# One engine loop over all eight expert jobs, and SBUF buffers at multiples of 512 bytes, in a two-layer MoE encoder

**Trace summary.** The page is one execution under the profiler, slowest core; times in us unless marked ns, Lnnn a source line. Parts: engine busy times, 40 slices in busy tenths (PEclk is TensorE's granted clock), DMA queues, the critical chain, the costliest instruction groups (busy, mean ns, idle before and its releaser), DMA issues.

```text
span 1652.2 us, 19534 instructions
## 1 busy us (share of the span) xinstructions
PE 1563.5 (95%) x7406; PEld 1288.8 (78%) x7407; DVE 1161.9 (70%) x889; ACT 978.8 (59%) x833; POOL 102.8 (6%) x75
## 2 busy tenths in 40 slices
PE   7989999999797999999997999999999999998995
PEld 7867888887576887888886887888888888887884
DVE  4765554456855887544443888888888888887885
ACT  4474433335654776433333776777777777776774
POOL 2600000000001201000001001001001001000000
PEclk9999999999996999999998999999999999999997
DMA  9924655554323999555555999999999999999993
GB/s 306 304 78 130 202 180 183 197 180 154 115 66 114 354 371 369 182 178 181 196 183 175 329 364 361 357 372 354 379 376 356 380 374 362 380 364 324 373 356 136
DMA packets 221783, 441.90 MB, mean 267 GB/s; under 512 B 10536, under 2 KB 10696, under 8 KB 221712
## 3 DMA queue, kind: packets, MB, share of 16 engines
q1 hardware_dynamic: 214752, 428.44, 73.9%
q0 software_dynamic: 6960, 12.45, 2.8%
HBM read 442.09 MB, written 10.53 MB: 274 GB/s over the span
## 4 chain that ended last, share of the span: by engine, by line
PE 90%; DVE 5%; ACT 2%; issue 1%; DMA 1%; ACTq 0%; POOL 0%; SPq 0%; POOLq 0%; DVEq 0%
PE ps L1165 27%; PE ps L1167 27%; PE ps L1166 27%; PE ps L1513 1%; DVE w_lo L802 1%; PE ps L1347 1%; PE ps L1349 1%; PE ps L1348 1%; PE ps L1265 1%; ACT w_hi L515 1%; PE ps L1302 1%; PE ps L1279 1%; DVE sc L921 1%; DVE sc L905 1%; DVE h L862 0%
## 5 line engine op out<-in xcount | busy, mean ns | idle before, releaser
L802 DVE TENSOR_TENSOR w_lo<-raw,w_hi 128x2048 fp32r<-128x2048 f32 x403 | 933.7, 2320 | 337.5 <-ACT w_hi L515 335.3
L515 ACT ACTIVATE w_hi<-raw 128x2048 fp32r<-128x2048 f32 x403 | 771.5, 1915 | 333.8 <-PE ps L1167 320.3
L1165 PE MATMUL ps<-w_hi,act_hi 128*128 128x512 f32 x1376 | 545.7, 397 | 27.4 <-issue 13.0
L1167 PE MATMUL ps<-w_hi,act_lo 128*128 128x512 f32 x1376 | 539.7, 392 | 0.0
L1166 PE MATMUL ps<-w_lo,act_hi 128*128 128x512 f32 x1376 | 539.7, 392 | 0.0
L1165 PEld LDWEIGHTS ps<-w_hi,act_hi 128*128 128x128 f32 x1376 | 260.6, 189 | 86.0 <-issue 20.1
L1167 PEld LDWEIGHTS ps<-w_hi,act_lo 128*128 128x128 f32 x1376 | 260.2, 189 | 55.8
L1166 PEld LDWEIGHTS ps<-w_lo,act_hi 128*128 128x128 f32 x1376 | 260.7, 189 | 52.9
L1165 PE MATMUL ps<-w_hi,hT_hi 128*128 128x512 f32 x616 | 246.1, 400 | 0.0
L1167 PE MATMUL ps<-w_hi,hT_lo 128*128 128x512 f32 x616 | 244.1, 396 | 0.0
L1166 PE MATMUL ps<-w_lo,hT_hi 128*128 128x512 f32 x616 | 244.0, 396 | 0.0
(11 more groups left out here) (167 smaller groups left out, 887.9 us busy)
## 6 DMA issues: line engine op xcount, KB each, us to landing
raw<-in_moe_w_gate SPq DMA_DIRECT2D x112, 1024.0 KB, 7.1
raw<-in_moe_w_up SPq DMA_DIRECT2D x112, 1024.0 KB, 7.2
raw<-in_moe_w_down SPq DMA_DIRECT2D x112, 1024.0 KB, 6.8
raw<-in_ffn_w_gate SPq DMA_DIRECT2D x14, 1024.0 KB, 5.1
raw<-in_ffn_w_up SPq DMA_DIRECT2D x14, 1024.0 KB, 5.1
raw<-in_ffn_w_down SPq DMA_DIRECT2D x14, 1024.0 KB, 5.0
raw<-in_na_w_qkv SPq DMA_DIRECT2D x12, 1024.0 KB, 14.5
raw<-in_gqa_w_qkv SPq DMA_DIRECT2D x6, 1024.0 KB, 5.1
```

Source lines behind the costliest of these rows:

```text
L515: act.activation(w_hi[:, n % SPLIT], raw[:, n % RAW], ACT.Copy).then_inc(hi_ready, 1)
L802: dve.tensor_tensor(w_lo[:, n % SPLIT], raw[:, n % RAW], w_hi[:, n % SPLIT].bitcast(F32), ALU.subtract).then_inc(lo_ready, 1)
L1165: pe.matmul(out, hi, wh, start=start, stop=False)
L1167: return pe.matmul(out, lo, wh, start=False, stop=stop)
```

**Old kernel.**

- time, median of 3 runs: 1657.01 us (1654.56 to 1657.1)
- profiled execution, its own time: 1654.04 us
- its span: 1652.2 us
- TensorE (PE) busy: 1563.5 us, 95% of the span
- VectorE (DVE), ScalarE (ACT) busy: 1161.9 us (70%), 978.8 us (59%)
- DMA, mean over the span: 267 GB/s
- stretch 1264 to 1384 us (inside a run of narrow jobs): PE busy 120.00 of 120.00 us, granted clock 1.00, DMA 371 GB/s
- last 20 us (1632 to 1652): PE busy 0.29 us

**Reference program.**

```python
# x: (1, 256, 1024) f32. Layer 0: neighbourhood attention + dense SwiGLU (D_FF = 3584).
# Layer 1: grouped-query attention + top-2-of-8 expert SwiGLU:
def moe_swiglu(h, w_router, w_gate, w_up, w_down):
    ht = h.reshape(B * S, D)
    logits = (ht @ w_router).astype(jnp.float32)
    top_vals, top_idx = lax.top_k(logits, TOP_K)
    gates = jax.nn.softmax(top_vals, axis=-1)
    gate_full = jnp.sum(jax.nn.one_hot(top_idx, N_EXPERTS, dtype=jnp.float32) * gates[..., None], axis=1)
    y = jnp.zeros((B * S, D), jnp.float32)
    for e in range(N_EXPERTS):
        y = y + gate_full[:, e:e + 1] * swiglu(ht, w_gate[e], w_up[e], w_down[e]).astype(jnp.float32)
    return y
# around each part: h = h + rmsnorm(part(rmsnorm(h, g)), g')
```

**Change tried.** There is one loop, over all eight jobs, so each engine has one copy of the code of a narrow and of a wide job. What the first and last jobs did apart is made uniform: job 0's second tile of rows, where that job is wide, comes by an indirect DMA and transposes; and every job, the last too, turns "the next job's" rows and splits three pieces of "the next job". After the last job these work on rows fetched once more and on data left in the raw buffers, and nobody uses the result. Semaphore counts are shifted so that job 0 needs no exception. GpSimd tells ScalarE through one semaphore that the output rows are free. Besides, an unused tensor of 384 bytes stands ahead of all buffers, the constants grow from 984 to 1024 columns, and a gap of 256 bytes stands after the small tensors, so that the buffers start at multiples of 512 bytes.

```diff
-C_ALL = C_ROW + T * TOP_K * 4
+C_END = C_ROW + T * TOP_K * 4
+C_ALL = 8 * P
+LEAD, GAP = 96, 64
...
+        ctx.enter_context(nc.sbuf_tensor("lead", [P, LEAD], F32))
         raw = sb("raw", [P, RAW, PK, COLS])
...
+        ctx.enter_context(nc.sbuf_tensor("gap", [P, GAP], F32))
         junk = sb("junk", [P, D], mybir.dt.bfloat16)
...
         def all_jobs(eng, wide_job, narrow_job):
 
-            by_width(eng, 0, wide_job, narrow_job)
-            with eng.Fori(1, E - 1) as j:
+            with eng.Fori(0, E) as j:
                 by_width(eng, j, wide_job, narrow_job)
-            by_width(eng, E - 1, wide_job, narrow_job)
...
+            for i in range(SPLIT):
+
+                sp.wait_ge(lo_ready, (E - 1) * FFN_PIECES + J0 + FFN_PIECES + i - RAW + 1)
+                sp.sem_inc(landed[(J0 + i) % RAW], 16)
...
-            for t in range(T):
-                fetch(1, t)
+            fetch(0, 1)
+            fetch(1, 0)
+            pool.wait_ge(x2_turned, 2)
+            pool.wait_ge(x_rows_in[1], 16)
+            fetch(1, 1)
             for j in range(E):
-                if j + 2 < E:
+                if j > 0:
+                    for t in range(T):
+                        pool.wait_ge(y_stored[t], 16 * j)
+                pool.sem_inc(y_emptied, 1)
+                if j + 2 <= E:
                     pool.wait_ge(x_turned, 2 * (j + 2))
-                    fetch(j + 2, 0)
-                pool.wait_ge(y_kept, 2 * (j + 1))
+                    fetch(min(j + 2, E - 1), 0)
+                pool.wait_ge(y_kept, 2 * (j + 2))
                 for t in range(T):
                     store(j, t)
...
                 split_until(J0 + FFN_PIECES, j)
-                if not is_last(j):
-                    keep_turned_rows(j + 1)
-                    split_piece(J0, j + 1)
-                    split_piece(J0 + 1, j + 1)
+                keep_turned_rows(j + 1)
+                split_piece(J0, j + 1)
+                split_piece(J0 + 1, j + 1)
                 act.wait_ge(gate_ready, j + 1)
-                y_free(j, 0)
+                act.wait_ge(y_emptied, j + 1)
                 act.wait_ge(piece_used, j * FFN_PIECES + (J0 + FFN_PIECES - 1))
                 keep_y(j, 0, slice(0, COLS), slice(4, 5))
-                if not is_last(j):
-                    split_piece(J0 + 2, j + 1)
+                split_piece(J0 + 2, j + 1)
                 act.wait_ge(piece_used, j * FFN_PIECES + (J0 + FFN_PIECES))
                 keep_y(j, 0, slice(COLS, D), slice(5, 6))
...
-                if not is_last(j):
-                    next_rows(j + 1, (6, 7))
+                next_rows(j + 1, (6, 7))
                 pe.wait_ge(fj["hT"], j * STEPS + STEPS)
```

More of the change, by code:

```diff
@@ L80, in constants @@
     c[:, C_SLOT:C_SLOT + E] = SEQ * np.arange(E)
-    row = c[:, C_ROW:].reshape(P, T, TOP_K, 4)
+    row = c[:, C_ROW:C_END].reshape(P, T, TOP_K, 4)
     token = np.arange(T)[None, :] * P + np.arange(P)[:, None]
@@ L238, in encoder_kernel @@
             sem("rows_known"))
+        y_emptied = sem("y_emptied")
         gate_ready, y_kept, y_stored = sem("gate_ready"), sem("y_kept"), [sem("y_stored_0"), sem("y_stored_1")]
@@ L256, in outputs @@
             return dst, src
[L259 to L263, removed]
         def by_width(eng, j, wide_job, narrow_job):
@@ L389, in _ @@
                 sp.wait_ge(y_last_stored[i], 16)
+                sp.wait_ge(x_rows_in[i], 16 * E)
             for t in range(T):
@@ L459, in _ @@
             pool.wait_ge(table_blank, 16)
-            payload = cst[:, C_ROW:C_ALL].rearrange("p (t k c) -> p t k c", t=T, k=TOP_K)
+            payload = cst[:, C_ROW:C_END].rearrange("p (t k c) -> p t k c", t=T, k=TOP_K)
             for t in range(T):
@@ L500, in _ @@
                     pool.wait_ge(x2_turned, 2 * (j + 2))
-                    pool.wait_ge(x_rows_in[1], 16 * (j + 1))
+                    pool.wait_ge(x_rows_in[1], 16 * (j + 2))
                     fetch(j + 2, 1)
@@ L727, in keep_y @@
                                scale=gate_now[:, t:t + 1]).then_inc(y_kept, 1)
-            def y_free(j, t):
-                if not is_first(j):
-                    act.wait_ge(y_stored[t], 16 * j)
             def narrow_job(j):
@@ L762, in wide_job @@
                 swiglu_both_tiles(J0, fj, j)
-                if not is_last(j):
-                    keep_turned_rows(j + 1, 1)
-                    split_piece(J0, j + 1)
-                    split_piece(J0 + 1, j + 1)
+                keep_turned_rows(j + 1, 1)
+                split_piece(J0, j + 1)
+                split_piece(J0 + 1, j + 1)
                 act.wait_ge(gate_ready, j + 1)
+                act.wait_ge(y_emptied, j + 1)
                 act.wait_ge(piece_used, j * FFN_PIECES + (J0 + FFN_PIECES))
                 for t in range(T):
-                    y_free(j, t)
                     keep_y(j, t, slice(0, D), slice(4 + 2 * t, 6 + 2 * t))
-                if not is_last(j):
-                    split_piece(J0 + 2, j + 1)
+                split_piece(J0 + 2, j + 1)
             keep_turned_rows(0)
+            act.sem_inc(y_kept, 2)
             act.wait_ge(rows_cleared, 2)
@@ L1090, in take_gate @@
             def take_gate(j):
[L1092 to L1095, removed]
+                dve.wait_ge(table_in, 16)
+                dve.wait_ge(y_kept, 2 * j + 2)
                 dve.tensor_copy(gate_now[:].unsqueeze(1), table[:, bass.ds(j, 1), :, 2]).then_inc(gate_ready, 1)
@@ L1119, in narrow_job @@
                 split_until(J0 + FFN_PIECES, j)
[L1120 to L1123, removed]
+                keep_turned_rows(j + 1)
+                for n in range(SPLIT):
+                    split_piece(J0 + n, j + 1)
             def wide_job(j):
                 split_at[0] = J0 + SPLIT
-                if is_first(j):
-                    dve.wait_ge(x_turned, 2)
-                    one_hot(P)
                 dve.wait_ge(x2_hi_ready, j + 1)
@@ L1456, in narrow_job @@
                         pe.wait_ge(fj["hT"], j * STEPS + s)
-                        if s == 1 and not is_first(j):
-                            pe.wait_ge(y_kept, 2 * j)
+                        if s == 1:
+                            pe.wait_ge(y_kept, 2 * j + 2)
                         for half in range(2):
@@ L1481, in first_step @@
                         token_blocks(n + half, half, 0, 4)
[L1482 to L1487, removed]
+                    pe.wait_ge(x_rows_in[1], 16 * j + 16)
+                    turn_rows(1, (6, 7), x2_turned)
                     take(n + 2, j)
@@ L1500, in wide_job @@
                 pe.wait_ge(fj["hT"], j * STEPS + STEPS)
-                if not is_last(j):
-                    next_rows(j + 1, (1, 3))
+                next_rows(j + 1, (1, 3))
                 for half in range(2):
```

**Effect.** New time over old: 0.9924, so faster.

| | before | after |
|---|---|---|
| median of 4 runs | 1655.78 us (1652.76 to 1657.1) | 1639.44 us (1637.88 to 1642.67) |
| ratio | | 0.9924, 95% interval 0.9908 to 0.994 |
| span of the profiled execution | 1652.2 us | 1636.0 us |
| steady narrow job (between the row transposes of two jobs) | 119.74 us | 118.55 us |
| seam into job 7 | 29.06 us | 22.68 us |

What follows compares the result with a forecast made beforehand. TensorE was taken to set the pace where the change acts. The sum was 1657.0 - 6.2 + 2.9 = 1653.7 us, put at 1653 with a small share of gain from alignment or job 2's seam; range 1638 to 1663.

Steps and rivals of the forecast that it cites:

- the alignment: Buffers moved to multiples of 512 bytes: counted as nothing, since VectorE and ScalarE have slack and TensorE awaits no DMA inside narrow jobs.
- A shorter matmul: If the alignment shortened the matmuls themselves, the gain could be far larger; no size given, range widened downwards.
- The seam out of the loop: Passage from the loop into job 7: becomes like the seams before it, 22.85 instead of 29.06 us, so -6.2 us.
- TensorE never stands still between two narrow jobs inside the loop: Between two narrow jobs inside the loop TensorE never stands still; only seams between copies of the code cost something.
- The tail: Last job and kernel end: the last job does what the others do at their end, together +2.9 us.
- The two foreseen parts: At the last job's end: TensorE turns eight more blocks, +0.9 us; ScalarE splits pieces around the output rows, about +2 us.
- Seams by the wide job: Pass from wide job 1 to narrow job 2, with its 8.8 us stop: no change counted.
- The feared stop of 8.8 us: Strongest opposing case: going back from job 0 to wide code not yet run costs such a stop, time 1662 us.
- The 8.8 us stop: From wide job 1 into narrow job 2: taken as a load of code this loop hadn't run yet; no change counted.
- The forecast for the loop: One loop over all jobs: -6.2 us at the seam into job 7 and +2.9 us at the end.

**Why the prediction was partly right.**

**The main cause of the measured outcome was counted as nothing.** The time was forecast at 1653 us, range 1638 to 1663, and came out at 1639.44 us, against 1655.78 before (ratio 0.9924). What made most of the gain is that the down matmuls became shorter, because the hidden rows they load and the weights they stream now start at the same remainder by 512 bytes. With the alignment alone and the three copies of the job code kept, the kernel took 1642.33 us where before took 1652.59 (ratio 0.9945): about 9 of the 12.6 us. The prediction said that VectorE and ScalarE have slack and no DMA holds TensorE up inside the jobs, and both hold: in a steady narrow job of before TensorE was busy all of 119.75 us, VectorE 105.70 and ScalarE 89.53, and with the change the last two stayed at 105.50 and 89.53. It concluded that the alignment brings nothing. That is the step that failed. A shorter matmul it only named as what widens the range downwards, without a size, so that the result lies just inside the lower end of the range is in part luck. TensorE bounds the expert jobs, and it was TensorE's own matmuls that became shorter: a matmul of a down product went from 0.234 to 0.227 us, a step of a narrow job from 16.99 to 16.81 us, a steady narrow job from 119.74 to 118.55 us. There are 1848 such matmuls, so 7.3 ns each (2.81 / 12 against 3.63 / 16 us) are 13.5 us at most. In the five stretches of the expert jobs between the seams the kernel with the alignment alone was 9.9 us shorter than before.

**The trace of before held the hint.** The down matmuls and the gate and up matmuls have the same shape and the same clock, and stood at 400, 396, 396 and at 397, 392, 392 ns. They differ in the buffer of one operand, the stationary one.

**What counts is not the multiple of 512, but that both operands of a matmul have the same remainder.** Before, the streamed weights lay 128 bytes past a multiple of 512 and the hidden rows, the stationary operand, 224: a distance of 96. With 32 bytes ahead of everything (160 and 256) the down matmuls stayed slow. With everything at 224 they were fast: 1643.48 us, ratio 0.9931 with an interval of 0.9911 to 0.9951, no large buffer at a multiple of even 64. With weights at 0 and hidden rows at 96 they were slow again, 119.75 us a job. Other buffers, the raw pieces among them, had the same remainder as the weights in every kernel. So the runs show that the hidden rows' distance from this whole group counts; that it is the distance from the streamed weights is the plain reading, as the matmul reads those two, and not shown by itself.

The page "SBUF — State Buffer" of the Trainium skill, section "Who interferes with whom", gives TensorE two read ports, one for the moving operand and one for loading weights, calls them independent, and says that PE and ACT never wait on anyone. Here the runs differ from it in a small way: by where the two operands lie to each other, the pitch is 0.227 or 0.234 us, 3%. What inside the chip makes the difference isn't shown by any run.

**The seam out of the loop: right.** The passage from job 6 into job 7, which left the loop for a copy of the code, was to give 6.2 us by becoming like a seam inside the loop. It took 29.06 us and takes 22.68; with the loop alone 22.86, with the alignment alone still 29.30. Before, TensorE stood still there twice, 4.2 us in all, and between the two stops the granted clock was 0.50 (1511.5 to 1514.6 us). The other five kernels with three copies have two such stops there too, of 3.6 to 5.7 us in all, and the two kernels with one loop none. But that TensorE never stands still between two narrow jobs inside the loop was too wide: the first such pass, from job 2 to job 3, took 27.01 us before, with a stop of 2.3 us.

That this was code loading stays inferred. The packets of the two instruction queues went from 52 and 19 to 45 and 15, which fits. The page "Runtime: NRT & Kernel Launch" of the Trainium skill, section "Instruction fetch mechanics", says that a taken branch to code outside the window held in the engine forces a fetch before work goes on; the seams fit it in part: the passes inside the loop from one narrow job to the next, from job 3 on, branch as well and show no stop in any kernel, while the jump to the last copy stopped TensorE 3.1 us in the trace of before.

**The tail: mis-sized.** What the last job and the end of the kernel lose by the uniform loop was put at +2.9 us and measured +4.4 us with the loop alone (28.78 to 33.21 us from the last hidden transposes to the end). The two foreseen parts came about as sized: 0.87 us of transposes for rows that nobody uses, and 1.8 us more until ScalarE writes the last output rows. Two more came: GpSimd's first store took 1.82 us instead of 0.98, and from the start of the last VectorE instruction to the end of the span it took 5.3 us instead of 4.4. Why these two grew wasn't tested.

**Seams by the wide job: counted as nothing, and about right in the whole change.** The feared stop of 8.8 us on going back from job 0 to the wide code didn't come. With the loop alone this stretch took 2.8 us more than before (17.80 against 15.04 us), with a granted clock of 0.50 for 5 us and no longer wait; in the changed kernel it took no more than with the alignment alone (16.38 and 16.49 us). Why the clock fell in some kernels and not in others wasn't tested. The 8.8 us stop of TensorE on the way from wide job 1 into narrow job 2 stayed at 8.7.

**The loop's balance.** The forecast for the loop was -3.3 us. The loop alone measured 1652.5 us against 1652.59, ratio 0.9994 with an interval of 0.9983 to 1.0006, so at most 2.8 us of gain. On top of the alignment it goes with a step from 0.9945 to 0.9924, about 3.5 us, though these two ratios were taken against different runs of before and their intervals overlap. The two terms that repeat are -6.2 and +4.4 us (-6.6 and +4.5 on top of the alignment), so about -2 us; the rest lies in seams that vary from kernel to kernel. Whether the loop is worth 1 or 3 us stays open.

**What to carry to other kernels.**

Where TensorE bounds a stretch, compare the pitch of matmuls of the same shape and clock that read different buffers; a few ns of difference can be a matter of where the buffers start. Try giving the streamed and the stationary operand the same remainder by 512 bytes. A common multiple is one way, and a pad that sets only the distance is another; a pad of 32 bytes ahead of everything did nothing here. And when several copies of a loop body are folded into one, count what the last pass now does for a pass that doesn't come, down to the engines that only follow it.

**What the runs showed of the hardware.**

Distance of the stationary hidden rows from the streamed weights, by 512 bytes, against the time of the matmul 128x512 (f32, high and low parts) in the same narrow jobs:

| weights, hidden rows at | distance | recorded mean ns of the three down matmuls (hi hi, lo hi, hi lo) | step us | steady job us |
|---|---|---|---|---|
| 0, 0 (alignment alone) | 0 | 393, 389, 390 | 16.80 | 118.51 |
| 224, 224 | 0 | 393, 389, 390 | 16.81 | 118.56 |
| 128, 320 | 192 | 396, 392, 390 | 16.85 | 118.89 |
| 128, 224 (before) | 96 | 400, 396, 396 | 16.99 | 119.75 |
| 160, 256 | 96 | 400, 396, 396 | 16.99 | 119.75 |
| 0, 96 | 96 | 400, 396, 397 | 16.99 | 119.75 |

Only the distances 0, 96 and 192 were measured, and whether 512 bytes or a smaller power of two is the period is open. Distance 192 rules out that every distance that is a multiple of 64 is fully fast.

A stop can have a second price. After the 8.7 us stop into job 2 the matmuls of the kernel after run at 0.43 us each for about 5 us; from 897 to 902 us the granted clock was 0.50, the lower of its two levels (1.2 GHz). This is its chain of waits:

```profile
894.62 2.37 issue
...
897.78 0.43 PE ps L1160
```

The 2.8 us wait for ScalarE ahead of the wide job was followed by such a stretch with the loop alone (0.50 from 654 to 659 us) and by none before (1.00 from 653 to 658 us).

The seams that stop TensorE aren't steady. In the six kernels that keep the three copies of the code, the seam into job 3 took 27.01, 24.63, 27.87, 24.13, 28.00 and 24.22 us, and that into job 7 from 28.23 to 30.41, in one profile each. So the spans of single profiles can't tell apart kernels that differ by 3 us or less. The steady narrow job can: it took 118.51, 118.55 and 118.56 us in the three kernels at distance 0 and 119.74 or 119.75 in the four at distance 96.
